# Looping the cached-attention stage, and splitting the branch weights by matrix instead of by column quarter

## The diff under test

It does two things. First, the eight-fold straight program of `attend_sample` becomes `stream` on all five engines: the first sequence is written out, the next seven pass through one hardware loop over a body of 24 groups, and the remaining distances are written out behind it. Order and distances stay as they are; the numbers waited for and the addresses come from registers inside the loop. Second, a branch slab in `finish` holds 512 columns of one matrix instead of 256 columns of both, loaded by one transfer. Steps f = 0 to 3 use slab 0 (`w_branch_a`) and slab 1 (`w_branch_b`), steps 4 to 7 slabs 2 and 3. Both slots are split again after step 3 and after step 7, where before one slot was split after every second step, and the first two `w_out` slabs are loaded behind all gates.

```diff
--- before.py
+++ after.py
@@ -686,15 +686,6 @@
         step(runs, n)
 
 
-def straight(runs, length, *stages):
-
-    for n in range(runs * length + max(behind for behind, _ in stages)):
-        for behind, stage in stages:
-            at, i = divmod(n - behind, length)
-            if 0 <= at < runs:
-                stage(at, i)
-
-
 def attend_sample(nc, a, sem, ident):
 
     with ExitStack() as ctx:
@@ -852,7 +843,7 @@
                 hold(sp)
                 load("V", a["cache_fox_v"], v_raw, v_in, b, i)
 
-            straight(DEC_BATCH, PER_BATCH, (0, load_keys), (EXP_BEHIND, load_values))
+            stream(sp, DEC_BATCH, PER_BATCH, (0, load_keys), (EXP_BEHIND, load_values))
             sp.wait_ge(o_out, 2 * DEC_BATCH + 1)
             for kind in (FOX, WIN):
                 sp.dma_start(a["o_s"][kind].rearrange("q p n -> p q n"), o_t[:, kind]).then_inc(o_stored, 16)
@@ -917,7 +908,7 @@
                            lfn_raw[:].unsqueeze(2).to_broadcast([N_SAMPLE, HEADS, DEC_SEQ])).then_inc(wide_laid, 1)
             gp.wait_ge(new_biased, 1)
             gp.tensor_copy(bias[:, PAST_LEN:], bias_new[:, 0, :]).then_inc(bias_tail, 1)
-            straight(DEC_BATCH, PER_BATCH, (0, per_batch), (EXP_BEHIND, values_lo))
+            stream(gp, DEC_BATCH, PER_BATCH, (0, per_batch), (EXP_BEHIND, values_lo))
 
         @block.scalar
         def _(act):
@@ -965,7 +956,7 @@
                 done(act, v_summed, group_index(b, i) - VV_RING)
                 act.activation(vv_hi[:, slot, 0:tiles, :], v_raw[:, i % RAW_RING, 0:tiles, :], ACT.Copy).then_inc(v_hi, 1)
 
-            straight(DEC_BATCH, PER_BATCH, (OUT_BEHIND, out_low), (EXP_BEHIND, exponentials), (0, keys_hi), (EXP_BEHIND, values_hi))
+            stream(act, DEC_BATCH, PER_BATCH, (OUT_BEHIND, out_low), (EXP_BEHIND, exponentials), (0, keys_hi), (EXP_BEHIND, values_hi))
 
         @block.vector
         def _(ve):
@@ -1074,7 +1065,7 @@
                     last = ve.tensor_copy(o_t[rows, kind, :, bass.ds(b * DEC_SEQ, DEC_SEQ)], view[rows, :, hh * DEC_SEQ:(hh + 1) * DEC_SEQ])
                 last.then_inc(o_out, 1)
 
-            straight(DEC_BATCH, PER_BATCH, (1, keys_lo), (OUT_BEHIND, out_rows), (OUT_TURN_BEHIND, out_diagonal), (3, scores_low), (TURN_P_BEHIND, probs_hi), (3, scores_sum),
+            stream(ve, DEC_BATCH, PER_BATCH, (1, keys_lo), (OUT_BEHIND, out_rows), (OUT_TURN_BEHIND, out_diagonal), (3, scores_low), (TURN_P_BEHIND, probs_hi), (3, scores_sum),
                    (TURN_P_BEHIND, probs_lo), (3, maximum), (TURN_P_BEHIND, denominator), (EXP_BEHIND, values_lo))
 
         @block.tensor
@@ -1149,7 +1140,7 @@
                     last = pe.matmul(o_ps[:], w, x, start=(group_first(i) and n == 0), stop=(group_last(i) and n == len(lots) - 1))
                 last.then_inc(v_summed, 1)
 
-            straight(DEC_BATCH, PER_BATCH, (OUT_TURN_BEHIND, turn_out), (0, turn_keys), (TURN_P_BEHIND, turn_probs), (2, score), (SUM_V_BEHIND, sum_values))
+            stream(pe, DEC_BATCH, PER_BATCH, (OUT_TURN_BEHIND, turn_out), (0, turn_keys), (TURN_P_BEHIND, turn_probs), (2, score), (SUM_V_BEHIND, sum_values))
 
 
 def key_tiles(s, qt):
@@ -1314,7 +1305,7 @@
             sp.dma_start(masks[:], a["c_masks"]).then_inc(in_small, 16)
             load_values(0)
             for n in range(2):
-                load_branch_slab(sp, a, w_raw, slab_loaded, n)
+                sp.dma_start(w_raw[:, n, :].rearrange("p (k n) -> p k n", k=4), branch_slab(a, n)).then_inc(slab_loaded[n], 16)
             for kind in (FOX, WIN):
                 sp.dma_start(o_all[:, kind * PAIRS:(kind + 1) * PAIRS, SEQ:N_TOK], a["o_s"][kind].rearrange("q p n -> p q n")).then_inc(sample_in, 16)
             with sp.Fori(0, PAIRS - 1) as p:
@@ -1542,13 +1533,10 @@
             stream(pe, PAIRS, CHUNKS, (SCORE_BEHIND, score), (TURN_BEHIND, turn), (WEIGH_BEHIND, weigh))
 
 
-def load_branch_slab(sp, a, w_raw, slab_loaded, n):
-
-    slot = n % 2
-    halves = w_raw[:, slot, :].rearrange("p (c k n) -> p c k n", c=2, k=4)
-    for kind, w in enumerate((a["w_branch_a"], a["w_branch_b"])):
-        src = w[0, :, n * 256:n * 256 + 256].rearrange("(k p) n -> p k n", p=P)
-        sp.dma_start(halves[:, kind], src).then_inc(slab_loaded[slot], 16)
+def branch_slab(a, n):
+
+    w = (a["w_branch_a"], a["w_branch_b"])[n % 2][0]
+    return w[:, (n // 2) * 512:(n // 2) * 512 + 512].rearrange("(k p) n -> p k n", p=P)
 
 
 def finish(nc, a, sem, ident, o_raw, w_raw, slab_loaded):
@@ -1595,13 +1583,10 @@
 
         @block.sync
         def _(sp):
-            def raw_free(n):
+            def load_slab(n, slot, src):
+
                 sp.wait_ge(slab_lo_done, n - 1)
                 sp.sem_inc(held, 1)
-
-            def load_slab(n, slot, src):
-
-                raw_free(n)
                 sp.dma_start(w_raw[:, slot, :].rearrange("p (k n) -> p k n", k=src.shape[1]), src).then_inc(slab_loaded[slot], 16)
 
             def load_gates(f):
@@ -1614,21 +1599,13 @@
             sp.dma_start(h[:, 0:Q_TILES, :], a["x_prompt"][0].rearrange("(t p) d -> p t d", p=P)).then_inc(x_in, 16)
             sp.dma_start(h[0:N_SAMPLE, Q_TILES, :], a["x_sample"].rearrange("b t d -> (b t) d")).then_inc(sample_in, 16)
             sp.dma_start(g2_row[:], a["norm2_g"][0].partition_broadcast(P)).then_inc(g2_in, 16)
-            def load_out(n):
+            for n in (2, 3):
+                load_slab(n, n % 2, branch_slab(a, n))
+            for f in range(2, KT):
+                load_gates(f)
+            for n in range(4):
                 rows = a["w_out"][0][(n % 2) * 512:(n % 2) * 512 + 512, (n // 2) * 512:(n // 2) * 512 + 512]
                 load_slab(n + 4, n % 2, rows.rearrange("(k p) n -> p k n", p=P))
-
-            for n in (2, 3):
-                raw_free(n)
-                load_branch_slab(sp, a, w_raw, slab_loaded, n)
-            for n in range(2):
-                load_gates(2 * n + 2)
-                load_gates(2 * n + 3)
-                load_out(n)
-            load_gates(6)
-            load_gates(7)
-            load_out(2)
-            load_out(3)
             long = DIL[2][0] - DEC_SEQ
 
             def copy_window(b, part):
@@ -1675,21 +1652,22 @@
         def _(act):
             def slab_part(n, rounds, slot):
 
-                transfers = rounds + min(rounds, 2) if isinstance(rounds, int) else rounds + 2
-                act.wait_ge(slab_loaded[slot], 16 * transfers)
+                act.wait_ge(slab_loaded[slot], 16 * rounds)
                 act.activation(w_hi[:, slot, :], w_raw[:, slot, :], ACT.Copy).then_inc(slab_hi_done, 1)
 
             slab_part(0, 1, 0)
             for kind in (FOX, WIN):
                 part = slice(kind * PAIRS, (kind + 1) * PAIRS)
                 act.activation(left_hi[:, part, 0:N_TOK], o_raw[:, part, :], ACT.Copy).then_inc(o_hi_done, 1)
-            slab_part(1, 1, 1)
+                if kind == FOX:
+                    slab_part(1, 1, 1)
             for f in range(KT):
                 act.wait_ge(gated, f + 1)
                 act.activation(right_hi[:, f, 0:N_TOK], first[:, f % 2, :], ACT.Copy).then_inc(mix_hi, 1)
-                if f % 2:
+                if f in (3, 7):
                     act.wait_ge(branch_done, f + 1)
-                    slab_part(f // 2 % 2, f // 4 + 2, f // 2 % 2)
+                    slab_part(0, f // 4 + 2, 0)
+                    slab_part(1, f // 4 + 2, 1)
             act.wait_ge(half_used, 1)
             slab_part(6, 4, 0)
             act.wait_ge(acc_done, 5)
@@ -1817,13 +1795,13 @@
             pe.sem_inc(relu_done, 2)
             for f in range(KT):
                 for kind in (FOX, WIN):
-                    if f % 2 == 0 and kind == FOX:
-                        pe.wait_ge(slab_lo_done, f // 2 + 1)
+                    if f % 4 == 0:
+                        pe.wait_ge(slab_lo_done, f // 2 + kind + 1)
                     if f == 0:
                         pe.wait_ge(o_lo_done, kind + 1)
                     if f >= 2:
                         pe.wait_ge(gated, f - 1)
-                    w_parts = [w[:, (f // 2) % 2, :].rearrange("p (c k n) -> p c k n", c=2, k=4)[:, kind, :, (f % 2) * P:(f % 2) * P + P] for w in (w_hi, w_lo)]
+                    w_parts = [w[:, kind, :].rearrange("p (k n) -> p k n", k=4)[:, :, (f % 4) * P:(f % 4) * P + P] for w in (w_hi, w_lo)]
                     for k in range(4):
                         for i, (w, x) in enumerate(((w_parts[0], left_hi), (w_parts[1], left_hi), (w_parts[0], left_lo))):
                             for half in range(HALVES):
```

## The computation

```python
# sample group: 8 sequences, 8 new tokens each, 4096 cached rows through a page table
s_past = jnp.einsum('bthd,bshd->bhts', q, k_past) * scale + cnew + suffix
p, _ = softmax_stats(jnp.concatenate([s_past, s_new], axis=-1), valid)
o_fox = jnp.einsum('bhts,bshd->bthd', p[..., :P], v_past) + jnp.einsum('bhts,bshd->bthd', p[..., P:], v_new)
# the same over three dilated windows (128, 512, 2048 rows of other caches), merged to o_dil
...
# finish, all 576 tokens
ya = o_fox.reshape(B, S, D_FOX) @ w_branch_a        # 512 -> 1024
yb = o_dil.reshape(B, S, D_DIL) @ w_branch_b        # 512 -> 1024
mixed = jax.nn.sigmoid(gate_a) * ya + jax.nn.sigmoid(gate_b) * yb
h = x + mixed @ w_out
u = jax.nn.relu(rmsnorm(h, norm2_g) @ w_up)
return h + (u * u) @ w_down
```

## Baseline

| | us |
|---|---|
| time, median of 3 (lowest, highest) | 1983.68 (1979.36, 1984.61) |
| the profiled execution | 1984.61 |
| its span | 1982.7 |
| TensorE busy | 1782.4 (90%) |
| VectorE busy | 1105.1 (56%) |
| ScalarE busy | 960.5 (48%) |
| GpSimd busy | 825.9 (42%) |
| queue of the loads and stores, share of 16 DMA engines | 63.1% |

### Its profile

One profiled execution on the slowest core, in us unless ns is written; L12 is line 12 of the kernel. 1 busy time (PEld: TensorE's weight loads), 2 busy tenths in 40 slices (PEclk: granted clock), 3 DMA queues, 4 the chain that ended last, 5 costly groups with the idle time before them and its releaser, 6 DMA issues. The chain is left out here.

```text
span 1982.7 us, 33311 instructions
## 1 busy us (share of the span) xinstructions
PE 1782.4 (90%) x10797; PEld 1565.2 (79%) x10797; DVE 1105.1 (56%) x2531; ACT 960.5 (48%) x1610; POOL 825.9 (42%) x448
## 2 busy tenths in 40 slices
PE   2989999999699999999999976787799699999998
PEld 2877878789688888888888845677698598989897
DVE  4465464721187778788778866767552351515151
ACT  3344443432157777777777755666621331313130
POOL 0143232410017678678677634323333233333331
PEclk8999999999899999999999986888999799999999
DMA  4343526254399999999999846546164366565662
GB/s 171 86 134 119 154 96 198 81 189 133 106 332 317 322 327 322 326 335 318 335 330 313 284 158 200 178 156 221 39 212 170 127 254 251 235 236 235 248 251 111
DMA packets 225243, 426.74 MB, mean 215 GB/s; under 512 B 24473, under 2 KB 85786, under 8 KB 223458
## 3 DMA queue, kind: packets, MB, share of 16 engines
q1 hardware_dynamic: 224258, 423.15, 63.1%
q0 software_dynamic: 864, 2.10, 0.4%
HBM read 392.63 MB, written 119.86 MB: 258 GB/s over the span
## 5 line engine op out<-in xcount | busy, mean ns | idle before, releaser
L902 POOL TENSOR_TENSOR vv_lo<-v_raw,vv_hi 128x1024 fp32r<-128x1024 f32 x178 | 400.5, 2254 | 187.6 <-ACT vv_hi L966 183.0
L1665 POOL TENSOR_TENSOR w_lo<-w_raw,w_hi 128x2048 fp32r<-128x2048 f32 x39 | 180.6, 4631 | 344.6 <-ACT w_hi L1680 344.6
L958 ACT ACTIVATE kt_hi<-ktp 128x1024 fp32r<-128x1024 f32 (+1 forms) x192 | 186.2, 970 | 115.3 <-PE ktp L1118 112.6
L982 DVE TENSOR_TENSOR kt_lo<-ktp,kt_hi 128x1024 fp32r<-128x1024 f32 (+1 forms) x192 | 220.4, 1148 | 9.6 <-ACT kt_hi L958 9.1
L1118 PE MATMUL ktp<-ident,k_raw 128*128 128x128 f32 x1440 | 195.0, 278 | 23.7 <-DMA k_raw<-in_cache_fox_k 23.0
L1118 PEld LDWEIGHTS ktp<-ident,k_raw 128*128 128x128 f32 x1440 | 166.9, 143 | 56.8 <-DMA k_raw<-in_cache_fox_k 28.7
L1134 PE MATMUL s_ps<-kt_hi,q_st 128*128 128x256 f32 (+3 forms) x768 | 205.9, 301 | 0.0
L966 ACT ACTIVATE vv_hi<-v_raw 128x1024 fp32r<-128x1024 f32 (+1 forms) x192 | 191.5, 997 | 10.7 <-PE o_ps L1149 8.0
L565 PE MATMUL acc<-w_hi,xn_hi 128*128 128x512 f32 x480 | 194.1, 404 | 1.7 <-DVE lz_neg L438 1.7
L1134 PE MATMUL s_ps<-kt_lo,q_st 128*128 128x256 f32 (+3 forms) x768 | 190.6, 282 | 0.0
L565 PE MATMUL acc<-w_lo,xn_hi 128*128 128x512 f32 x480 | 189.9, 396 | 0.0
(11 more groups left out here) (224 smaller groups left out, 4219.9 us busy)
## 6 DMA issues: line engine op xcount, KB each, us to landing
k_raw<-in_cache_fox_k SPq DMA_DIRECT2D x256, 256.0 KB, 6.4
v_raw<-in_cache_fox_v SPq DMA_DIRECT2D x256, 256.0 KB, 5.5
out_win_kv_sample<-in_cache_win_kv SPq DMA_DIRECT2D x32, 2040.0 KB, 9.4
w_raw<-in_w_in SPq DMA_DIRECT2D x32, 1024.0 KB, 5.5
k_raw<-in_cache_win_kv SPq DMA_DIRECT2D x40, 512.0 KB, 10.5
v_raw<-in_cache_win_kv SPq DMA_DIRECT2D x40, 512.0 KB, 12.1
w_raw<-in_w_up SPq DMA_DIRECT2D x16, 1024.0 KB, 5.3
w_raw<-in_w_down SPq DMA_DIRECT2D x16, 1024.0 KB, 5.0
```

Source lines behind the costliest of these rows:

```text
L902: gp.tensor_tensor(vv_lo[:, slot, 0:tiles, :], v_raw[:, i % RAW_RING, 0:tiles, :], vv_hi[:, slot, 0:tiles, :].bitcast(F32), ALU.subtract). ...
L958: act.activation(kt_hi[:, slot, :, 0:n], ktp[:, i % 2, :, 0:n], ACT.Copy).then_inc(k_hi, 1)
L982: ve.tensor_tensor(kt_lo[:, slot, :, 0:n], ktp[:, i % 2, :, 0:n], kt_hi[:, slot, :, 0:n].bitcast(F32), ALU.subtract).then_inc(k_lo, 1)
L1665: gp.tensor_tensor(w_lo[:, slot, :], w_raw[:, slot, :], w_hi[:, slot, :].bitcast(F32), ALU.subtract).then_inc(slab_lo_done, 1)
```

## On the chip

Change in run time: +3.3%.

| | before | after |
|---|---|---|
| time, median, us | 1982.78 (1979.36 to 1984.61, 4 runs) | 2047.23 (2045.13 to 2049.21, 4 runs) |
| the profiled execution, us | 1984.61 | 2044.95 |
| its span, us | 1982.7 | 2043.3 |
| start of `finish` in the span, us | 1432.37 | 1465.65 |
| from there to the first transpose of the normed `h` | 110.2 | 136.2 |

The kernel is 3.3% slower: ratio 1.0327, 95% interval 1.0308 to 1.0347, or 64.45 us. The two profiled executions lie 60.34 us apart; 33.3 us of it arise before `finish` starts and 26.0 us between its start and the first transpose.

A forecast was written before the change was run, and what follows sets the result against it. The prediction took TensorE to bound `finish`, and TensorE and the transfers to be nearly full in the cached attention. It summed 1983.7 + 24 for `finish` + 7 for loop turns = 2015 us, with 8 chances in 10 for 2001 to 2036.

The forecast's parts named there:

- 24 us forecast: In `finish`: waits summing to 21.2 us plus 1.6 us for each of two stalls, about 24 us lost.
- a wait of 9.4 us: In `finish`, before step 4 and before the first `w_out` slab: TensorE idles until the GpSimd subtraction ends, 9.4 us each.
- start to the read of step 0: Start of `finish`: slab 1 must be split before the second half of step 0, about 1 us.
- The wait of 1.4 us forecast for the second slab: In `finish`, step 4: slab 3 is ready 4.6 us later, after half a step of 3.2 us, 1.4 us more.
- The slow restarts: In `finish`, after each of the two stalls: TensorE runs slowly after idleness, 1.6 us each.
- a term that was absent: In `finish`, step 4: the 1.4 us wait for slab 3.
- three that were too small: In `finish`: about 1 us for splitting slab 1 at the start, and 1.6 us for each of two slow restarts.
- 7 us forecast (0 to 20): Cached attention: seven added loop turns and register arithmetic at 1 us a turn, 7 us, with 0 to 20 possible.
- 1 us for each of seven turns: Cached attention: each turn of the loop, with all five engines turning, costs 1 us.
- a stretch of 130 us that holds a turn: Up and down products: TensorE shows 130.00 of 130 us busy across a loop turn, so a turn can be free.
- about 2 us of slack in 70: Cached attention: TensorE, busy 67.94 of 70 us, has only about 2 us of slack per 70 us.

## Review

### Why the prediction was wrong in size, and right in direction

The prediction said slower, 2015 us, 2001 to 2036; the kernel took 2047.23 us, 64.45 more than the kernel before. The main cause is the hardware loop of the cached attention. With the new slabs of `finish` alone the kernel took 2005.42 us, 23.5 more than before, which leaves 41 us to the loop (no run looped all five engines without the new slabs). The traces give the loop less: `finish` starts 33.3 us later in the changed kernel and itself takes 26.0 us longer up to the first transpose of the normed `h`. So the loop costs 33 to 41 us; how much of the 64.45 us belongs to each part within that is open. Two of the five engines make this price. The loop on VectorE alone cost 34.7 us, on SyncE, which issues the loads, 32.3 us, and on TensorE, ScalarE and GpSimd together 0.9 us of 1982 (ratio 0.9994 to 1.0015).

**`finish`: 24 us forecast, 23.5 us by the medians, 26.0 us by the traces.** The prediction reasoned that both weight slots are in use until step 3 ends, so the split of the next slab, hidden before behind two steps of the other slot, would come out as a wait of 9.4 us, and again before `w_out`. That mechanism was right: TensorE waited 9.40 us for GpSimd twice. Its parts, in us, with "read" for VectorE's first read of a step's product:

| part | forecast | before | after | longer by |
|---|---|---|---|---|
| start to the read of step 0 | 1.0 | 14.85 | 17.16 | 2.3 |
| read of step 3 to read of step 4 | 9.4 + 1.4 + 1.6 | 6.4 | 18.1 | 11.7 |
| read of step 7 to the first transpose of the normed `h` | 9.4 + 1.6 | 50.6 | 62.6 | 12.0 |

The wait of 1.4 us forecast for the second slab did not show: from its return at 1511.37 us until that slab was ready (1506.82 + 9.00 = 1515.82 us) TensorE had a granted clock of 0.50, its lower level of 1.2 GHz, and issued 18 of the 24 matmuls of step 4's first half, so it had no need of the slab yet. The slow restarts were put at 1.6 us each and came to 2.3 and 2.6 us (11.7 - 9.4 and 12.0 - 9.4). So the total is close partly by luck: a term that was absent stands against three that were too small.

**The cached attention: 7 us forecast (0 to 20), 33 to 41 us measured.** This is the step that failed. The prediction took 1 us for each of seven turns, and argued from the up and down products, where a stretch of 130 us that holds a turn shows TensorE busy throughout. The row was read rightly, but it could not bear the price. VectorE is busy for only 45.55 of those 130 us and the transfers have a share of 0.69, so a gap of either may fall into slack there. In the cached attention the loop has seven rounds and so six backward jumps, and VectorE stands still for 5.5 to 6.9 us at each of them and for 1.0 to 1.6 us more shortly behind it, 43.9 us in all, with nothing to wait for in the profile. SyncE issues nothing for 6.1 to 6.5 us at each turn when VectorE is straight. Each of the two alone cost the kernel 5 to 6 us a jump (34.7 / 6 and 32.3 / 6), where 1 us was put for all engines together. With VectorE's body doubled, so that two jumps are left of six, the cost fell from 34.7 to 11.5 us: on VectorE the jump is what costs, not the waits on registers. SyncE's body was not doubled; that its price is the jump's rests on the holes, which stand at its six turns.

**Why a turn could not be hidden.** The prediction had TensorE at 67.94 of 70 us and the transfers at a share of 0.97, and concluded that there were about 2 us of slack in 70. That was right and should have set the upper end: a gap of 6 us in whatever feeds either of the two comes through for 5 to 6 us. VectorE splits the keys that TensorE needs next, and only two key buffers in PSUM lie between the two, so TensorE idled for part of each gap (at one jump of VectorE's loop alone it issued 27 matmuls in 6 us where 47 are usual); then it ran at a granted clock of 0.72 in the next 6 us and issued 26. SyncE's gap drained the transfers (share 0.29 in 6 us behind it, with VectorE straight and the other four looped), and with SyncE's loop alone TensorE waited for loaded keys 26.5 us in 30 places, against 9.3 us in 11 before.

**Why the two do not add.** 34.7 + 32.3 = 67.0 us apart, 33 to 41 us together. The traces say the same: `finish` starts 29.1 us later with VectorE's loop alone, 27.4 us with SyncE's and 33.3 us in the changed kernel. There TensorE's waits for loaded keys are 8.7 us, no more than the 9.3 us of the kernel before, and its waits for VectorE's subtraction are 19.8 us, much as with VectorE's loop alone (18.9 us; 0.7 us before). So VectorE's gaps show in full and SyncE's hardly. This fits transfers that catch up while VectorE stands still; it was read from the traces and not isolated by a run.

**What the engines do in the gap.** They seem to fetch instructions. The queue q14 moved 2 to 4 packets of 8 KB in every one of the 14 long gaps of the three runs that looped VectorE or SyncE alone, where about 0.4 in such a time would be usual (an estimate from 29 packets in 400 us with all programs straight). In five turns it moved 42 packets with VectorE in a loop and 41 with SyncE, against 29; with only the other three looped it moved 22, and queue q8, which empties only where TensorE is in a loop, fell from 24 packets to none. So, as far as packets can tell, VectorE's and SyncE's bodies are fetched again at each round and TensorE's is not.

The Trainium skill, "Runtime: NRT & Kernel Launch", section "Instruction fetch mechanics", says that a taken branch whose target lies outside the window of pages held by the engine forces a fetch before it can go on, and that TensorE's window is larger than the others'. The trace agrees in that each gap holds such packets and that TensorE, in a loop, has none. That the length of a body decides which engine pays was not shown: no run shortened a body, and none measured one against a window. Nor is it shown what fills all 6 us, since the packets themselves take 0.3 to 0.5 us each (an estimate from 0.2% and 0.3% of 16 engines over 400 us, for 41 and 42 packets). The load on the DMA engines does not seem to set the length: with each loop alone the gap is 6.1 to 6.4 us on SyncE, with the transfers running dry, and 5.9 to 7.5 us on VectorE, with a share near 1.

### What to carry to other kernels

Price a hardware loop engine by engine, and not by TensorE's rows: a backward jump over the body of 24 groups left VectorE and SyncE idle for about 6 us each, while the loops of TensorE, ScalarE and GpSimd cost nothing that could be measured. Where a stage has 2 to 3% of slack, keep the programs of the engines that pay straight (or put more work into each round, which on VectorE cut the price about as it cut the jumps), and loop only the others. And two weight slots should not come free at the same step, where each can be split while the other is in use: that alone cost two waits of 9.4 us and a slow restart of 2.3 to 2.6 us after each.

### What the runs showed of the hardware that was not expected

- A backward jump of a loop with 24 groups in its body stopped VectorE for 5.5 to 7.5 us (in the changed kernel and with its loop alone) and SyncE for 6.1 to 6.5 us (with VectorE straight; 4.3 to 6.5 us in the changed kernel); looping TensorE, ScalarE and GpSimd through the same 24 groups did not change the time (ratio 1.0004).
- In each such gap of a run that looped VectorE or SyncE alone, the instruction queue q14 moved 2 to 4 packets of 8 KB.
- Twelve idle times of VectorE were put down to "issue", 43.9 us in all, in the changed kernel. SyncE's were in no list of waits at all and showed only as holes in its timeline and as a DMA share of 0.24 to 0.29.
- The two gaps cost 67.0 us one by one and 33 to 41 us together.
